# One change in four places of a two-block transformer kernel: operand addresses, two GpSimd jobs, the order of gram copies, and where the output projection's first weights land

### What is the reference?

```python
# first block: RWKV-7 + forgetting attention + native sparse attention, then a convolved feed-forward
def wkv7_scan(r, w, k, v, a, b):        # 4 heads of 64
    def step(state, inp):
        r_t, w_t, k_t, v_t, a_t, b_t = inp
        sa = jnp.einsum('bhvk,bhk->bhv', state, a_t)
        state = (state * w_t[:, :, None, :] + sa[..., None] * b_t[:, :, None, :]
                 + v_t[..., None] * k_t[:, :, None, :])
        return state, jnp.einsum('bhvk,bhk->bhv', state, r_t)
# second block
x = x + 0.5 * swiglu(rms_norm(x, ffn1_norm[i]), ...)
x = x + token_mixer(rms_norm(x, mix_norm[i]), ...)   # dilated, difference and top-128 selected attention, gated branches, w_out
x = x + 0.5 * swiglu(rms_norm(x, ffn2_norm[i]), ...)
```

### What was edited?

Four things change together.

1. `LEFT_MARGIN`, 32 bytes, is allocated first on the left, which moves every left-side tensor up by 32; `APART` of in_2a, in_2b and in_2c goes from 352 to 480, which moves their w_hi and w_lo by another 128. The distances (w_hi - h_hi) mod 512 become 0 for conv_up, both ffn_up, in_2a, in_2b and in_2c, and 256 for branches; those that were 0 stay 0.
2. In rwkv, `by_pool` of the half tiles comes after the 28 quarters, and `keep_gram(i + 1)` is issued by DVE ahead of the adds of step i, where `keep_gram(i)` was.
3. In select, the 11 key tiles come first. POOL multiplies each whole tile; SP copies the upper halves of the keys to the odd tiles by DMA; after group 3 POOL clears the upper halves with three fills.
4. The second out stage uses the raw slots of branches (`slots_of`) on the right: the SP program of branches loads them as each slot is split for the last time. `out2_slots` keeps the place from being given to others.

```diff
-APART = {"in_2a": 352, "in_2b": 352, "in_2c": 352, "branches": 224}
-RIGHT_MARGIN = 224
+APART = {"in_2a": 480, "in_2b": 480, "in_2c": 480, "branches": 224}
+LEFT_MARGIN, RIGHT_MARGIN = 32, 224
...
+        sb("left_margin", [P, LEFT_MARGIN // 4])
...
-        self.raw = s.sb("raw", [P, RAW, kt, P], side=side)
+        self.raw = s.sb("raw", [P, RAW, kt, P], side=side) if raw is None else raw
...
+    def load_into_slots_of(self, other, sp):
+        for j in range(RAW):
+            sp.wait_ge(other.split, other.units - RAW + j + 1)
+            self.load_unit(sp, j, 0)
...
         def _(pool):
-            halves.by_pool(pool, halves_copied)
             for i in range(7 * NCH):
...
+            pool.wait_ge(q_ready, 7 * NCH)
+            halves.by_pool(pool, halves_copied)
...
-                if i in LATE_GRAMS:
-                    keep_gram(i)
+                if i + 1 in LATE_GRAMS:
+                    keep_gram(i + 1)
                 dve.wait_ge(x_done, i + 1)
...
             sp.dma_start(causal[:], causal_dram).then_inc(causal_in, 16)
+            for n in keys:
+                sp.wait_ge(normed, n + 1)
+                sp.dma_start(odd_keys[n][upper], heads[n][upper]).then_inc(halves_moved, 16)
...
             for g, members in enumerate(groups):
                 pool.wait_ge(rooted, g + 1)
                 for n in members:
                     pool.wait_ge(scaled, n + 1)
-                    if odd_keys[n] is None:
...
-                    c.add(pool.tensor_tensor(odd_keys[n][upper], heads[n][upper], factor[upper], ALU.mult))
-                    pool.tensor_tensor(heads[n][lower], heads[n][lower], factor[lower], ALU.mult).then_inc(normed, 1)
-                    c.settle()
-                    c.add(pool.memset(heads[n][upper], 0.0))
+                    pool.tensor_tensor(heads[n], heads[n], rstd[:, g % 2, n % group], ALU.mult).then_inc(normed, 1)
+                if g == clear_after:
+                    pool.wait_ge(halves_moved, 16 * len(keys))
+                    pool.wait_ge(normed, members[-1] + 1)
+                    for odd_rows in to_clear:
+                        pool.memset(odd_rows, 0.0).then_inc(halves_cleared, 1)
+                    pool.wait_ge(halves_cleared, len(zeros) + len(to_clear))
...
             st.load(sp)
+            load_next()(sp)
...
+            out2 = sum_stage(nc, old, "out2", A["w_out_2"][0], lambda k: tile(y, k), x_t, 1.0, ahead=True, slots_of=gates,
+                             unscaled=lambda: Unscaled(h, x_t, last_gain, last_total), load_next=lambda sp: load_up(sp))
+            load_out = next(out2)
             finish(branches)
```

More of the change, by code:

```diff
@@ L262, in __init__ @@
     def __init__(self, s, units, kt, source, rhs, per=1, outputs=None, banks=None, before=None,
-                 rounds=rounds, side="left", hold=False, ahead=False):
+                 rounds=rounds, side="left", hold=False, ahead=False, raw=None):
         self.units, self.kt, self.source, self.rhs, self.per = units, kt, source, rhs, per
         self.banks, self.outputs, self.rounds = banks or RAW // per, outputs, rounds
-        self.raw = s.sb("raw", [P, RAW, kt, P], side=side)
+        self.raw = s.sb("raw", [P, RAW, kt, P], side=side) if raw is None else raw
         self.loaded = [s.sem(f"loaded{j}") for j in range(RAW)]
@@ L449, in column_stage @@
 def column_stage(nc, old, name, weights, tiles, rhs, store, chunks=1, by_vector=False, ahead=False,
-                 load_next=None, late=None, idle=0, side="left", unscaled=None, roots=None, unrolled=False):
+                 load_next=None, late=None, idle=0, side="left", unscaled=None, roots=None, unrolled=False, slots_of=None):
     kt = weights(0, 0).shape[1]
@@ L457, in column_stage @@
                     lambda j, k: rhs((j % chunks) * kt + k), per=chunks, ahead=ahead, hold=True, side=side,
-                    rounds=all_rounds if unrolled else rounds)
-        yield st.load_first
+                    rounds=all_rounds if unrolled else rounds, raw=None if slots_of is None else slots_of.raw)
+        yield st.load_first if slots_of is None else lambda sp: st.load_into_slots_of(slots_of, sp)
         st.place(s)
@@ L2860, in scale_and_split, with select_and_norm @@
             dve.tensor_tensor(lo, self.normed[:, h], hi.bitcast(F32), ALU.subtract).then_inc(self.split, 1)
-def select_and_norm(nc, old, qi, ki, w_idx, causal_dram, penalty, ident_r, heads, gain, square, odd_keys, zeros, squares):
+def select_and_norm(nc, old, qi, ki, w_idx, causal_dram, penalty, ident_r, heads, gain, square, odd_keys, zeros, to_clear, squares):
     rounds_of_8 = TOPK // 8
@@ L2890, in select_and_norm @@
                                                            ("squared", "totals", "logged", "rooted", "scaled", "normed"))
-        parted = s.sem("parted")
+        halves_moved, halves_cleared = s.sem("halves_moved"), s.sem("halves_cleared")
+        upper = slice(HD, P)
+        clear_after = 3
+        keys = [n for n in range(len(heads)) if odd_keys[n] is not None]
         block = s.block()
@@ L2950, in _ @@
         def _(pool):
-            lower, upper = slice(0, HD), slice(HD, P)
-            c = Count(pool, parted)
             for zero in zeros:
-                c.add(pool.memset(zero, 0.0))
+                pool.memset(zero, 0.0).then_inc(halves_cleared, 1)
+            pool.wait_ge(halves_cleared, len(zeros))
             for g, members in enumerate(groups):
@@ L3013, in _, with gated_branches @@
                                                         -MASKED, ALU.mult, ALU.add))
-def gated_branches(nc, old, h, o, kts, w_in, branches, heads_norm, output):
+def gated_branches(nc, old, h, o, kts, w_in, branches, heads_norm, output, load_next):
     views = [view(w) for w in branches]
@@ L3030, in gated_branches @@
                     side="right")
-        yield st.load_first
+        yield st
         y = output()
@@ L3233, in second_block @@
             inputs.close()
-            tiles = [(qa[:, t], 0 if t < 6 else 1) for t in range(12)] + [(qb[:, t], 2 if t < 4 else 3) for t in range(8)]
-            tiles += [(qc[:, t], 4 if t < 2 else 5) for t in range(3)]
+            tiles = [(qa[:, t], 1) for t in range(6, 12)] + [(qb[:, t], 3) for t in range(4, 8)] + [(kc, 5)]
+            tiles += [(qa[:, t], 0) for t in range(6)] + [(qb[:, t], 2) for t in range(4)] + [(qc[:, t], 4) for t in range(2)]
             again = ExitStack()
@@ L3242, in second_block @@
             kc_odd = flat(square[:, LEVELS:LEVELS + TT])
-            odd_keys = [None] * 6 + [ka_odd[:, t] for t in range(6)] + [None] * 4 + [kb_odd[:, t] for t in range(4)]
-            odd_keys += [None] * 2 + [kc_odd]
+            odd_keys = [ka_odd[:, t] for t in range(6)] + [kb_odd[:, t] for t in range(4)] + [kc_odd] + [None] * 12
             select_and_norm(nc, old, qi, ki, w_idx, scratch[TAB_FOX], penalty, ident_r, [t for t, _ in tiles],
                             lambda n: gain[:, tiles[n][1]:tiles[n][1] + 1], square, odd_keys,
-                            [ka_odd[0:HD], kb_odd[0:HD], kc_odd[0:HD]], o)
+                            [ka_odd[0:HD], kb_odd[0:HD], kc_odd[0:HD]],
+                            [qa[HD:P, 6:12], qb[HD:P, 4:8], kc[HD:P]], o)
             dilated_attention(nc, old, qa, ka_odd, va, scratch, o_a)
@@ L3271, in second_block @@
                            lambda: load_down, side="right", roots=(last_total, lambda: last_total))
-            project_and_sum(nc, old, "out2", A["w_out_2"][0], lambda k: tile(y, k), x_t, 1.0,
-                            unscaled=lambda: Unscaled(h, x_t, last_gain, last_total), load_next=next(up))
+            load_up = next(up)
+            slots_end = 9 * P + P + 4 * T + 4 * KD * T + RAW * KD * P
+            late_end = T + 2 * KD * T + RAW * KD * P
+            with nc.sbuf_tensor("out2_slots", [P, slots_end - late_end], F32, side="right"):
+                finish(out2)
     with Pair(nc, "ffn2_hidden", KF) as hidden:
```

12 lines of the change are left out of this document (3 added, 9 removed).

### What does the profiler show before the change?

How to read it: one execution, slowest core, us unless ns; L and a number is a source line. 1 busy time by engine, 2 the same in 40 slices (tenths; PEclk the granted TensorE clock), 3 DMA queues, 4 the chain that set the end, 5 groups by cost and what they waited for, 6 DMA issues and landing times. The chain is left out here.

```text
span 2562.8 us, 30368 instructions
## 1 busy us (share of the span) xinstructions
PE 2321.1 (91%) x10971; PEld 1828.1 (71%) x10971; DVE 1064.3 (42%) x1960; ACT 967.4 (38%) x1421; POOL 428.2 (17%) x427
## 2 busy tenths in 40 slices
PE   5699686998899989799999999994799997999999
PEld 3478575786588868488878786961687886888787
DVE  6485334564544522422223333139474334333322
ACT  2133112453455522434432211348575433444311
POOL 0010520240122210211110000127350000222200
PEclk7898898999899999899999999996899999999999
DMA  6871001102233232133333222200113323333331
GB/s 229 279 227 44 1 1 47 58 2 66 58 91 97 82 102 79 37 95 98 90 99 100 72 83 95 81 19 0 30 54 82 90 57 99 98 92 96 91 101 62
DMA packets 349165, 210.45 MB, mean 82 GB/s; under 512 B 21532, under 2 KB 329938, under 8 KB 349037
## 3 DMA queue, kind: packets, MB, share of 16 engines
q1 hardware_dynamic: 348075, 208.40, 27.7%
q10 hardware_dynamic: 995, 0.82, 0.1%
HBM read 206.48 MB, written 9.24 MB: 84 GB/s over the span
## 5 line engine op out<-in xcount | busy, mean ns | idle before, releaser
L227 PE MATMUL ffn_up_psum<-h_hi,ffn_up_w_hi 128*128 128x512 f32 x704 | 279.2, 397 | 0.0
L228 PE MATMUL ffn_up_psum<-h_lo,ffn_up_w_hi 128*128 128x512 f32 x704 | 278.3, 395 | 0.0
L229 PE MATMUL ffn_up_psum<-h_hi,ffn_up_w_lo 128*128 128x512 f32 x704 | 278.3, 395 | 0.0
L322 DVE TENSOR_TENSOR ffn_up_w_lo<-ffn_up_raw,ffn_up_w_hi 128x1024 fp32r<-128x1024 f32 x88 | 107.7, 1225 | 338.3 <-ACT ffn_up_w_hi L318 338.3
L318 ACT ACTIVATE ffn_up_w_hi<-ffn_up_raw 128x1024 fp32r<-128x1024 f32 x88 | 93.0, 1059 | 177.4 <-PE ffn_up_psum L229 174.2
L227 PEld LDWEIGHTS ffn_up_psum<-h_hi,ffn_up_w_hi 128*128 128x128 f32 x704 | 132.2, 188 | 33.5 <-DVE ffn_up_w_lo L322 1.3
L228 PEld LDWEIGHTS ffn_up_psum<-h_lo,ffn_up_w_hi 128*128 128x128 f32 x704 | 132.2, 188 | 32.8 <-issue 0.3
L229 PEld LDWEIGHTS ffn_up_psum<-h_hi,ffn_up_w_lo 128*128 128x128 f32 x704 | 132.1, 188 | 32.2
L227 PE MATMUL conv_up_psum<-h_hi,conv_up_w_hi 128*128 128x512 f32 x352 | 140.3, 399 | 0.0
L228 PE MATMUL conv_up_psum<-h_lo,conv_up_w_hi 128*128 128x512 f32 x352 | 139.5, 396 | 0.0
L229 PE MATMUL conv_up_psum<-h_hi,conv_up_w_lo 128*128 128x512 f32 x352 | 139.4, 396 | 0.0
(11 more groups left out here) (675 smaller groups left out, 5448.5 us busy)
## 6 DMA issues: line engine op xcount, KB each, us to landing
conv_up_raw<-in_ffn_up_dram SPq DMA_DIRECT2D x44, 512.0 KB, 3.9
ffn_up_raw<-in_ffn_w_gate_dram SPq DMA_DIRECT2D x44, 512.0 KB, 3.6
ffn_up_raw<-in_ffn_w_up_dram SPq DMA_DIRECT2D x44, 512.0 KB, 3.6
ffn_down_raw<-in_ffn_w_down_dram SPq DMA_DIRECT2D x32, 704.0 KB, 4.8
in_a_mod_slots<-in_ada_w_dram SPq DMA_DIRECT2D x16, 1024.0 KB, 7.1
branches_raw<-in_w_in_dram SPq DMA_DIRECT2D x24, 512.0 KB, 3.6
down_raw<-in_ffn_down_dram SPq DMA_DIRECT2D x16, 704.0 KB, 4.8
mod_slots<-in_ada_w_dram SPq DMA_DIRECT2D x4, 2048.0 KB, 13.8
```

The costliest lines, as they stand in the source:

```text
L227: pe.matmul(out, w_hi, r_hi, start=start, stop=False)
L228: pe.matmul(out, w_hi, r_lo, start=False, stop=False)
L229: return pe.matmul(out, w_lo, r_hi, start=False, stop=stop)
L322: dve.tensor_tensor(self.lo[:, j % PAIRS], self.raw[:, j], self.hi[:, j % PAIRS].bitcast(F32), ALU.subtract)\
```

### How long did it take before?

| stage | w_hi | h_hi | (w_hi - h_hi) mod 512 |
|---|---|---|---|
| in_a | 182368 | 116832 | 0 |
| in_b (256 wide: weights move) | 165984 | 116832 | 0 |
| out, first block | 149600 | 116832 | 0 |
| down, ffn_down | 155360 | 42720 | 0 |
| out, second block | 110336 | 61184 | 0 |
| conv_up | 149216 | 210688 (right) | 480 |
| ffn_up, twice | 155360 | 210688 (right) | 480 |
| in_2a, in_2b | 157792 | 210688 (right) | 352 |
| in_2c | 141408 | 210688 (right) | 352 |
| branches | 94176 | 199424 (right; o_hi 166656) | 224 |

### What happened to the run time?

New time over old: 0.9734, so faster.

The changed kernel takes 2498.05 us (median of 4 runs, 2496.2 to 2501.82); the kernel before, beside it, 2566.61 (4 runs). The ratio is 0.9734, 95% interval 0.9723 to 0.9746: 2.7% faster. 2497 was forecast, with a range of 2487 to 2514.

A forecast was written before the change was run, and what follows sets the result against it. PE, busy 91%, was taken to bound the kernel, by its matmul rate and its standstills. Gains of 32.1 + 24.5 + 8.7 + 3.5 = 68.8 us gave 2498.2, stated as 2497 us, range 2487 to 2514.

The forecast's parts named there:

- Distances: Seven slow stages: with distances of 0 or 256 mod 512, matmuls speed up to 226.7 ns, together 32.1 us.
- rival B: Slow stages: height or side of the inputs, not the distance, makes the two rates; 2529 us, chance 0.11.
- rival C: Distances hold in part: branches stays slow (+5.4) or 480 is wrong for in_2 (+6.1); 2508 us, chance 0.10.
- Rival E: Matmul stages: at distance 0 weight loads are no longer hidden; slower from 241.3 ns, 2608 us at 250 ns, chance 0.04.
- Half tiles: rwkv: with quarters first, PE's wait for the first quarter goes, 13.6 us, bounds 12.3 and 15.0.
- Grams: rwkv: ten waits of 1.15 us for the gram before go, 11.5 us, less 0.6 once for step 3's adds.
- Rival D: rwkv: POOL work moved behind the quarters reaches the stage's end and copies delay DVE; 2502 us, chance 0.03.
- select: select: POOL, without the extra key instructions, ends earlier; 8.7 us, bounds 7 and 9.8.
- POOL is still last, just behind DVE: End of select: POOL ends at 1790.3, after DVE at 1789.28, which underlies the 8.7 us.
- out: Seam from branches to out: with weights loaded ahead, ACT starts at 2120.86 instead of 2124.35; 3.5 us, bounds 2.5 and 5.
- Sum: Whole kernel: the four parts' gains, 32.1 + 24.5 + 8.7 + 3.5 = 68.8 us.

The follow-up runs named there:

- e1: Changed kernel with the distances of before (no left margin, 352 in the three in_2 stages): 2530.71 us, ratio to the kernel before 0.985.
- e2: Changed kernel with an unused tensor ahead of w_hi in ten stages, giving other distances mod 256: 2536.64 us in one run.
- e4: Changed kernel with POOL's half tiles ahead of the quarters again and select's norms as before: 2517.57 us, ratio to the kernel before 0.9793.
- e3: Changed kernel with gram i kept ahead of step i's adds again and the second out stage loading its own first weights: 2511.37 us, ratio 0.9776.
- e5: Changed kernel with POOL's three long fills of select after group 2 instead of group 3: 2496.64 us in one run.
- e6: Changed kernel without POOL's last seven multiplies in select, so work is left out: 2489.9 us in one run.
- e8: Changed kernel with 6, 3 and 6 calls of unread matmuls behind conv_up, both ffn_up and branches: 2493.04 us, ratio to the kernel before 0.9706.

### Why the prediction came out right

- **Distances, 32.1 us.** Right in what sets the rate, in the period and in the size; why the distance matters was not part of it and stays open. Rate by rate 226.5 to 227.2 ns; conv_up and ffn_up gave 20.9 us (20.6 forecast), branches 4.75 (5.4), the in_2 stages 4.0 in this trace and 6.4 with in_2c at 112.1 (6.1). 256 is as good as 0, by branches. e1 gives all of it back; e2 ends rival B and rival C. Rival E, a rate above 240, was seen nowhere.
- **Half tiles, 13.6 us.** Right; e4 shows a wait of 12.7 and a stage 14.8 to 16.6 us longer, at or above the upper bound given, 15.0. The sum took nothing for the restart at the slower clock, which stood only in the bound.
- **Grams, 11.5 - 0.6 us.** Right: 11.4 us of waits return in e3. The two parts and the rest of the stage together: 24.9 in the traces, 24.5 forecast. The wait of the second half for the adds, 0.58, was covered by the gram.
- **Rival D** asked whether the fitted-in POOL work would reach the stage's end. It ended 12.5 us before the last matmul.
- **select, 8.7 us.** Too much: 6.1, under its own lower bound of 7. The step that failed is "POOL is still last, just behind DVE". POOL's last three multiplies took 4.2 us from the first one's start (4.4 forecast); but DVE's end was carried over from the kernel before, 81.6 us behind select's first matmul, and it went to 85.3, of which 2.4 are the five passes. The other 1.3 lie in the first 22 us of the stage: the first MAX8 starts 21.8 us behind select's first matmul (20.5 before), because L2985 met a second fill; ACT's end came 1.3 later with it, which the prediction had kept in place. So the miss has two halves: everything came 1.3 later, and DVE ended 1.4 behind POOL. The first half is no steady effect of the change, as those fills are the same in both kernels: L2985 took 4.32 us in five of the ten traces of the changed kernel and its variants, and 2.58 in the others. The prediction priced POOL beside a busy DVE (1.28 or 1.53 for a multiply) and never DVE beside a busier POOL, though the earlier trace rows had the pair 1.20 and 0.68. Long fills and whole-tile multiplies now lay beside the first two of these passes, where POOL had been idle for 3.1 us before; e5 and e6 measure it.
- **out, 3.5 us.** Right for the pause, 9.47 to 5.92. In the profiled execution out itself took as long as before, 48.25 and 48.48 us; e8 shows that 2.3 us of it are the slow clock behind the pause.
- **Sum.** 68.8 forecast; in the two traces 29.6 + 24.9 + 6.1 + 3.5 = 64.1 from the parts, less 1.3 in the stages that nothing was done to. The 68.6 of the medians meets the forecast partly by luck: select fell short by 2.6, rwkv and in_2 gave about 2 more, and what the slow clock takes differs by several us between executions.

### What carries over to other kernels?

Where a kernel streams matmuls back to back, look at the distance between the addresses of the stationary and the moving operand before anything else: 160 bytes of padding in all were worth 1.2 to 1.3% here, at no other cost that a run showed. When work of GpSimd is packed closer, price what VectorE loses beside it, pass by pass, and consider giving a short tail of GpSimd's work to VectorE instead of running both. A pause of 3 to 6 us of TensorE costs its own length and then up to 2.3 us more in the stage behind; matmuls into a free bank under the pause take that back, if their count is reckoned from their own measured time.

### What did the runs show of the hardware?

- A streamed 128x128 by 128x512 fp32r matmul follows the last after 226.5 to 227 ns when the two operands' addresses differ by a multiple of 256 bytes, and after 228.9 (192) or 232.4 to 234.3 ns (32, 64, 96, 128, 160, 224) at the other distances tried. The Trainium skill (TensorE: Matmul & The Clock Gate, Step-by-step: what each phase is for) gives weights and moving operand independent read ports. If the distance were therefore free, all rates would be the same; they differ by up to 3.4%.
- VectorE's passes over 128x256, 384 and 512 elements, alone and beside GpSimd: scan 2.82 and 5.77 us, scalar_tensor_tensor 1.46 and 4.62, tensor_tensor 1.48 and 4.69, tensor_scalar to fp32r 0.88 and 4.09 (beside multiplies), tensor_scalar 1.06 and 2.54 (beside fills). MAX8 and MATCH_REPLACE8 did not change beside fills. A tensor_scalar over 128x32 that starts 0.1 us behind a fill ended with it or with the fill after it (2.58 or 4.32 us).
- Behind the pauses of 3.42 us (first ffn_down) and 5.92 us (out) the granted clock was 0.50 for 6 to 7 us; with matmuls under all but 0.8 us of the pause it was 1.00 in both (e8).
